# Expert gate and up weights loaded as 512 features by 1024 columns and used in two half-chunks, in a 256-token two-block transformer on one core

## The chip, the cores and the metric

The kernel runs on one core of one Trainium2 chip. The metric is device time in microseconds (us), the median of the runs of one kernel. All data are 32-bit floats.

## The reference, cut to what matters

The program takes 256 tokens of 1024 features through a first block (attention and a linear recurrence) and then through a second block of two layers; the second layer ends in a mixture of eight experts. Each token goes to two of the eight, and expert `e` computes, for the rows `x` routed to it,

```
y = (silu(x @ w_gate[e]) * (x @ w_up[e])) @ w_down[e]
```

with `w_gate` and `w_up` of 1024 by 3584 and `w_down` of 3584 by 1024. The results come back weighted by the router's gate and are added to the tokens. A final normalisation ends the program. The three matrices of one expert are 44 MB, and all eight experts are computed in full, so this part reads 352 MB from memory.

## The kernel before

Only the expert stage, `experts_first` (L2668), and the function that names its loads, `expert_weight` (L2651), matter here. The stage takes up to 96 routed rows per expert. They are split in 64 "wide" rows and 32 "narrow" rows, so that the TensorE array of 128 columns holds two copies of the wide rows (one half for gate, one for up) or four copies of the narrow rows (two quarters for gate, two for up).

**Loads.** SyncE (SP) issues all weight loads in one order, 21 per expert, 2 MB each: `expert_weight(a, e, i)` gives load `i`. Loads 0 to 13 are gate and up by turns: load `2c` is gate and `2c + 1` is up, each with all 1024 features of the 512 output columns of chunk `c` (`NC` = 7 chunks). In memory such a load has rows of 2 KB. Loads 14 to 20 are `w_down`, 512 rows of 1024 columns, in rows of 4 KB. They go into a ring of `SLOTS` = 7 slots. Load `n` may start when load `n - 7` has been used: SP waits at L2698 for the counter `weights_used`, and TensorE raises that counter from the first matmul that follows the use. The first seven loads are planned in `program` (L3161) and issued before the stage starts.

**TensorE's order.** The order of the work is written out by hand at the end of the TensorE program (from L2799). For each expert:

- `chunk(e, c, ...)` (L2724) for the seven chunks. It first waits for the two loads, and from the third chunk on for `hid64` and `hid32`, which say that VectorE has emptied the accumulator bank that chunk `c - 2` used. Then L2737 does the wide rows: eight blocks of 128 features, each one gate and one up matmul of 512 columns, which accumulate in the two halves of one bank. Then L2745 does the narrow rows: eight blocks, each four matmuls of 256 columns, into the four quarters of another bank. In the trace each matmul of the program is two TensorE instructions, so a chunk is a run of 32 wide ones and a run of 64 narrow ones.
- Between the chunks stand `turn_chunk` (L2751), which transposes the 96 by 512 hidden rows of a finished chunk (L2760, 4 instructions), and, for chunks 0 and 1, `scatter` (L2765), which spreads the last expert's result over the tokens (L2772, 4 instructions). Chunks 0 and 1 are turned together after chunk 2.
- `gather` (L2707) picks the next expert's rows, the last chunk is turned, and seven `down(e, c)` (L2778) follow. Each uses one load: 16 wide instructions (L2785) and 32 narrow ones (L2794), with two waits ahead of them.

**The other engines.** For each chunk ScalarE takes silu of the gate half (L2832, L2836), VectorE multiplies it by the up half (L2888, L2892) and raises `hid64` and `hid32`, and ScalarE copies the transposed rows out (`copy_turned`, L2823, L2825). At the end of an expert both copy the result out (L2843, L2846, L2903, L2906), and VectorE adds the scattered rows to the tokens (`add`, L2871).

If an expert had more than 96 rows, `experts_rest` (L2915) would run more rounds behind a flag; it uses the same loads.

Of the kernel before, what the change touches and what calls it, by code (L numbers as in the profile page):

```python
# [24 lines left out]
P = 128  # L25
SEQ = 256
NT = SEQ // P
DM = 1024
KD = DM // P
BANK = 512  # L30
# [2617 lines left out]
LOADS = 3 * NC  # L2648


def expert_weight(a, e, i):  # L2651
    w_gate, w_up, w_down = (a[n][0] for n in ("moe_w_gate_2", "moe_w_up_2", "moe_w_down_2"))
    if i < 2 * NC:
        c = i // 2
        return (w_gate, w_up)[i % 2][e, :, c * BANK:(c + 1) * BANK].rearrange("(k p) n -> p k n", p=P)
    c = i - 2 * NC
    return w_down[e, c * BANK:(c + 1) * BANK, :].rearrange("(k p) n -> p k n", p=P)


def slot_of(core, i):  # L2660
    return core.moe_slots[i % SLOTS]


def expert_slot(core, i):
    return core.ring[:, slot_of(core, i), :].rearrange("p (k n) -> p k n", n=BANK if i < 2 * NC else DM)


def experts_first(core, a, r, xn, gain):  # L2668
# [19 lines left out]
    with Phase(core, "places_ready", "gathered", "xg_ready", "gate64", "up64", "gate32", "up32", "silu64", "silu32",  # L2688
# [13 lines left out]
        def _(pe):  # L2702
# [4 lines left out]
            def gather(e, release):  # L2707
                x = (NC * e) % 2
                pe.wait_ge(places_ready, e + 1)
                if e:  # L2710
                    pe.wait_ge(hid64, NC * e - 1)
                    pe.wait_ge(hid32, NC * e - 1)
                for j, bank in enumerate((wide_out[x], narrow_out[x])):
                    for k in range(4):
                        rows = slice((4 * j + k) * P, (4 * j + k + 1) * P)
                        for tt in range(NT):
                            mm = pe.matmul(bank[:, k * FIRST:(k + 1) * FIRST], xn[:, tt, rows], place[e % 2][:, tt, :],  # L2717
                                           start=(tt == 0), stop=(tt == NT - 1))
                            if release:
                                mm.then_inc(core.weights_used, release)  # L2720
                                release = 0
                    pe.transpose(bank[0:FIRST, 384:512], gated[e % 2][:, j, :], ident).then_inc(gathered, 1)

            def chunk(e, c, release):  # L2724
                g = NC * e + c
                out, narrow = wide_out[g % 2], narrow_out[g % 2]
                if c == 0:
                    pe.wait_ge(xg_ready, e + 1)
                if g >= 2:
                    pe.wait_ge(hid64, g - 1)  # L2730
                    pe.wait_ge(hid32, g - 1)
                landed(e, 2 * c)
                landed(e, 2 * c + 1)
                w = [expert_slot(core, 2 * c), expert_slot(core, 2 * c + 1)]
                for k in range(KD):
                    for n, half in enumerate((lower, upper)):
                        mm = pe.matmul(out[half, :], xgT[:, k, 0:64], w[n][:, k, :], start=(k == 0), stop=(k == KD - 1))  # L2737
                        if release:
                            mm.then_inc(core.weights_used, release)
                            release = 0  # L2740
                        if k == KD - 1:
                            mm.then_inc((gate64, up64)[n], 1)
                for k in range(KD):
                    for q in range(4):
                        mm = pe.matmul(narrow[quarter[q], 0:256], xgT[:, k, 64:96],  # L2745
                                       w[q // 2][:, k, (q % 2) * 256:(q % 2 + 1) * 256], start=(k == 0), stop=(k == KD - 1))
                        if k == KD - 1 and q == 1:
                            mm.then_inc(gate32, 1)
                mm.then_inc(up32, 1)

            def turn_chunk(e, c, release):  # L2751
                g = NC * e + c
                pe.wait_ge(hid64, g + 1)
                pe.wait_ge(hid32, g + 1)
                if c >= 2:
                    pe.wait_ge(hidT_ready, g - 1)
                elif e:
                    pe.wait_ge(added, 4 * e)
                for k in range(4):
                    mm = pe.transpose(turn_out[c % 2][:, k * P:(k + 1) * P], hid[g % 3][:, k * P:(k + 1) * P], ident)  # L2760
                    if release and k == 0:
                        mm.then_inc(core.weights_used, release)
                mm.then_inc(turned, 1)

            def scatter(e, tt, release, banks):  # L2765
                if tt == 0:
                    pe.wait_ge(ys_by_vector, e + 1)
                    pe.wait_ge(ys_by_scalar, e + 1)
                elif banks is turn_out:
                    pe.wait_ge(added, 4 * e + 2)  # L2770
                for half in range(2):
                    mm = pe.matmul(banks[half][:, :], spreadT[e % 2][0:FIRST, tt * P:(tt + 1) * P],  # L2772
                                   ys[0:FIRST, half * BANK:(half + 1) * BANK], start=True, stop=True)
                    if release and half == 0:
                        mm.then_inc(core.weights_used, release)
                mm.then_inc(scattered, 1)

            def down(e, c):  # L2778
# [3 lines left out]
                for k in range(4):  # L2782
                    first, last = c + k == 0, c == NC - 1 and k == 3
                    for n, half in enumerate((lower, upper)):
                        mm = pe.matmul(y_wide[half, :], hidT[:, 4 * c + k, 64:128], w[:, k, n * BANK:(n + 1) * BANK],  # L2785
                                       start=first, stop=last)
                        if c and k + n == 0:
                            mm.then_inc(core.weights_used, 1)
                if c == NC - 1:
                    mm.then_inc(down64, 1)  # L2790
                for k in range(4):
# [7 lines left out]
            gather(0, 0)  # L2799
# [17 lines left out]
            scatter(NE - 1, 0, 1, turn_out)  # L2817
            scatter(NE - 1, 1, 0, wide_out)

        @block.scalar  # L2820
        def _(act):
            for e in range(NE):
# [4 lines left out]
                for c in range(NC):  # L2827
# [9 lines left out]
                    if c == 2:  # L2837
                        copy_turned(0)
                    if c >= 2:
                        copy_turned(c - 1)  # L2840
                copy_turned(NC - 1)
# [8 lines left out]
        def _(dve):  # L2850
# [30 lines left out]
            for e in range(NE):  # L2881
                for c in range(NC):
                    g = NC * e + c
                    dve.wait_ge(silu64, g + 1)
                    dve.wait_ge(up64, g + 1)
                    if g >= 3:
# [9 lines left out]
                    if c < 2 and e:  # L2896
                        add(e - 1, c, turn_out)
# [17 lines left out]
def experts_rest(core, a, r, xn, gain):  # L2915
# [11 lines left out]
    ys = take(DM)  # L2927
    spread_now = take(SEQ)
    used0, landed0 = core.moe_used, list(core.moe_landed)
    slot = lambda i: expert_slot(core, i)  # L2930
    rounds = range(2)

    with Alone(core, "places_ready", "spread_turned", "spread_copied", "gathered", "gathered_copied", "gate_ready",
# [6 lines left out]
        def _(sp):  # L2940
            def load(e, i, n):
                sp.wait_ge(core.weights_used, e * LOADS + (used0 + n * NE * LOADS + i - SLOTS + 1))
                if not isinstance(e, int):
                    sp.sem_inc(slots_granted, 1)
                sp.dma_start(slot(i), expert_weight(a, e, i)).then_inc(core.landed[slot_of(core, i)], 16)

            with when(sp, r.flag):
                for n in rounds:
# [167 lines left out]
def program(nc, a, out, constants):  # L3116
    ctx = ExitStack()
    with ctx:
# [191 lines left out]
```

## Time and profile before

| what | value |
|---|---|
| median of 3 runs | 1999.93 us (1999.01 to 2001.07) |
| time of the profiled execution | 2004.52 us |
| its span, first to last instruction | 2002.7 us |
| TensorE (PE) matmul busy | 1937.7 us, 97% of the span |
| weight load of TensorE (PEld) busy | 968.5 us, 48% |
| VectorE (DVE) busy | 428.2 us, 21% |
| ScalarE (ACT) busy | 287.9 us, 14% |
| memory read | 473.64 MB, 239 GB/s over the span |
| expert stage, first wide matmul to last add | 997.32 us to 1986.95 us |

How to read it: the profiled execution is one run, so a sum of row durations is set against its span; the median of the timed runs is 4.6 us below its time. A busy TensorE includes matmuls that overlap, because two (or four) run side by side in the array's column groups, so the length of a run of matmuls is read from the start of its first one to the start of what follows, not from the duration of one.

### The profile page before, as it was taken

The page shows a single profiled execution, that of the slowest core. Times are in us where ns is not written, and L with a number is a line of the kernel's source. Part 1 is how long each engine was busy: PE and PEld are TensorE (multiplying, and loading weights), DVE is VectorE, ACT ScalarE, POOL GpSimd, SP SyncE. Part 2 cuts the span into 40 slices and gives each one's busy share as a digit, 9 for nine tenths or more (in the row PEclk, how much of TensorE's full clock was granted, in tenths as well). Part 3 has the DMA queues.
Part 4 walks back from the last instruction along what each step waited for, and adds up shares of the span by engine and source line. Part 5 has one row for each costly group of instructions (what it writes and reads, how often), then busy time and mean ns, then how long its engine had stood idle before and what let it go on. Part 6 is the DMA issues. An engine that isn't in the chain of part 4 may idle for free. (4 is left out here: it accounts for less than half of the span.)

```text
span 2002.7 us, 29431 instructions
## 1 busy us (share of the span) xinstructions
PE 1937.7 (97%) x13248; PEld 968.5 (48%) x13248; DVE 428.2 (21%) x871; ACT 287.9 (14%) x566; POOL 32.8 (2%) x46
## 2 busy tenths in 40 slices
PE   7999999999999999999799999999999999999996
PEld 4486654457644454577544343443434434344342
DVE  2633323213410000234311110201101011010111
ACT  1210220222210000333110010100101011010110
POOL 0100000001000000010000000000000000000000
PEclk9999999999999999999799999999999999999998
DMA  9732226443144343443389999999999999999990
GB/s 273 241 133 86 85 94 228 138 143 127 43 145 149 112 161 100 171 168 110 112 317 380 335 366 367 339 376 336 371 345 358 380 328 378 342 362 376 330 378 26
DMA packets 220304, 481.00 MB, mean 240 GB/s; under 512 B 14316, under 2 KB 27244, under 8 KB 220045
## 3 DMA queue, kind: packets, MB, share of 16 engines
q1 hardware_dynamic: 213472, 472.02, 64.9%
q10 hardware_dynamic: 6702, 7.03, 1.2%
q8 instruction: 108, 1.77, 0.4%
q14 instruction: 22, 0.18, 0.0%
HBM read 473.64 MB, written 5.38 MB: 239 GB/s over the span
## 5 line engine op out<-in xcount | busy, mean ns | idle before, releaser
L1288 PE MATMUL bank<-ring,work 128*128 128x512 f32 (+4 forms) x1632 | 673.4, 571 | 18.5 <-ACT work L1502 3.6
L1288 PEld LDWEIGHTS bank<-ring,work 128*128 128x128 f32 x1632 | 306.1, 192 | 357.6 <-issue 324.3
L2737 PE MATMUL bank<-ring,work 128*64 128x512 f32 x1792 | 396.9, 595 | 0.8 <-DVE work L2868 0.8
L2737 PEld LDWEIGHTS bank<-ring,work 128*64 128x64 f32 x1792 | 123.7, 137 | 244.6 <-issue 243.5
L2745 PE MATMUL bank<-ring,work 128*32 128x256 f32 x3584 | 205.0, 380 | 0.0
L2785 PE MATMUL bank<-ring,work 128*64 128x512 f32 x896 | 204.6, 598 | 0.0
L2745 PEld LDWEIGHTS bank<-ring,work 128*32 128x32 f32 x3584 | 110.8, 110 | 112.7 <-issue 45.4
L2888 DVE TENSOR_TENSOR work<-work,bank 64x512 f32<-64x512 f32 x56 | 38.7, 692 | 375.3 <-ACT work L2832 375.3
L2785 PEld LDWEIGHTS bank<-ring,work 128*64 128x64 f32 x896 | 59.3, 136 | 117.0 <-issue 117.0
L2794 PE MATMUL bank<-ring,work 128*32 128x256 f32 x1792 | 108.3, 382 | 0.0
L2832 ACT ACTIVATE work<-bank 64x512 f32<-64x512 f32 x56 | 33.0, 589 | 397.1 <-PE bank L2737 397.1
L2794 PEld LDWEIGHTS bank<-ring,work 128*32 128x32 f32 x1792 | 52.5, 109 | 74.3 <-issue 45.4
L2892 DVE TENSOR_TENSOR work<-work,bank 32x256 f32<-32x256 f32 x112 | 46.9, 418 | 151.3 <-ACT work L2836 150.6
L2903 DVE COPY work<-bank 64x512 f32<-64x512 f32 x8 | 5.5, 693 | 288.8 <-PE bank L2785 288.8
L2843 ACT COPY work<-bank 64x512 f32<-64x512 f32 x8 | 4.6, 581 | 285.6 <-PE bank L2785 285.6
L2836 ACT ACTIVATE work<-bank 64x256 f32<-64x256 f32 x56 | 21.1, 376 | 168.3 <-PE bank L2745 168.3
L2448 DVE SCALAR_TENSOR_TENSOR work<-bank,work 128x512 f32<-128x512 f32 (+1 forms) x12 | 8.5, 707 | 142.0 <-PE bank L1288 142.0
L2825 ACT COPY work<-bank 128x512 f32<-128x512 f32 x56 | 32.0, 587 | 34.5 <-PE bank L2760 34.5
L2717 PE MATMUL bank<-work 128*128 128x96 f32 x256 | 33.7, 291 | 2.7 <-DVE work L2858 2.7
L2760 PE MATMUL bank<-work 128*128 128x128 f32 x224 | 34.5, 283 | 0.8 <-issue 0.8
L2717 PEld LDWEIGHTS bank<-work 128*128 128x128 f32 x256 | 33.1, 209 | 2.8 <-DVE work L2858 2.8
L1300 PEld LDWEIGHTS bank<-work 128*128 128x128 f32 x224 | 26.3, 141 | 13.7 <-issue 13.2
(343 smaller groups left out, 1209.1 us busy)
## 6 DMA issues: line engine op xcount, KB each, us to landing
ring<-in_moe_w_gate SPq DMA_DIRECT2D x56, 2048.0 KB, 10.1
ring<-in_moe_w_up SPq DMA_DIRECT2D x56, 2048.0 KB, 8.8
ring<-in_moe_w_down SPq DMA_DIRECT2D x56, 2048.0 KB, 12.6
ring<-in_w_in SPq DMA_DIRECT2D x20, 2048.0 KB, 8.1
ring<-in_w_out SPq DMA_DIRECT2D x6, 2048.0 KB, 8.9
ring<-in_dense_w_gate SPq DMA_DIRECT2D x5, 2048.0 KB, 8.5
ring<-in_dense_w_up SPq DMA_DIRECT2D x5, 2048.0 KB, 7.8
ring<-in_dense_w_down SPq DMA_DIRECT2D x5, 2048.0 KB, 7.9
```

What stands on the lines that cost most here:

```text
L1288: mm = pe.matmul(banks(j)[:, 0:width], x[:, k0 + kt, tt * P:(tt + 1) * P], w[:, kt, c0:c0 + width], start=first and n == 0, stop=last and ...
L1300: mm = pe.transpose(core.banks(j)[:, n * P:(n + 1) * P], src[:, tt, k * P:(k + 1) * P], core.ident)
L2717: mm = pe.matmul(bank[:, k * FIRST:(k + 1) * FIRST], xn[:, tt, rows], place[e % 2][:, tt, :], start=(tt == 0), stop=(tt == NT - 1))
L2737: mm = pe.matmul(out[half, :], xgT[:, k, 0:64], w[n][:, k, :], start=(k == 0), stop=(k == KD - 1))
L2745: mm = pe.matmul(narrow[quarter[q], 0:256], xgT[:, k, 64:96], w[q // 2][:, k, (q % 2) * 256:(q % 2 + 1) * 256], start=(k == 0), stop=(k == ...
L2760: mm = pe.transpose(turn_out[c % 2][:, k * P:(k + 1) * P], hid[g % 3][:, k * P:(k + 1) * P], ident)
L2785: mm = pe.matmul(y_wide[half, :], hidT[:, 4 * c + k, 64:128], w[:, k, n * BANK:(n + 1) * BANK], start=first, stop=last)
L2794: mm = pe.matmul(y_narrow[quarter[q], 0:256], hidT[:, 4 * c + k, 0:32], w[:, k, q * 256:(q + 1) * 256], start=first, stop=last)
L2825: nc.scalar.copy(hidT[:, 4 * c:4 * c + 4, :], turn_out[c % 2][:, :].rearrange("p (k t) -> p k t", t=P)) .then_inc(hidT_ready, 1)
L2832: nc.scalar.activation(sil[g % 2][upper, 0:BANK], wide_out[g % 2][lower, :], ACT.Silu).then_inc(silu64, 1)
L2888: dve.tensor_tensor(hid[g % 3][upper, :], sil[g % 2][upper, 0:BANK], wide_out[g % 2][upper, :], ALU.mult) .then_inc(hid64, 1)
L2892: last = dve.tensor_tensor(hid[g % 3][0:32, (q - 2) * 256:(q - 1) * 256], sil[g % 2][quarter[q], BANK:BANK + 256], narrow_out[g % 2][quart ...
```

## The change

It changes the shape of loads 0 to 11 of each expert and the order of the matmuls that use them. Chunks 0 to 5 are taken as three pairs (`PAIRS` = 3). For pair `q`, loads `4q` and `4q + 1` are gate and up with features 0 to 511 of the pair's 1024 columns, and loads `4q + 2` and `4q + 3` the same with features 512 to 1023; each is 2 MB as before, in rows of 4 KB. Chunk 6 keeps its old two loads. `chunk` gets a list of feature blocks (`ks`) and its loads, and does the wide run and the narrow run for these blocks only: the first half of chunk `2q`, the first half of `2q + 1`, then the second halves of both. Their two accumulator banks stay open from the first half to the second. The turns and scatters are placed anew between the halves, and ScalarE's copies and VectorE's adds follow that order. The release of used slots is collected in `pending` and hung on the next matmul (`give_back`). `experts_rest` keeps the old loads by `chunk_weight` and `chunk_slot`; the first seven loads in `program` take the new shape.

```diff
 def expert_weight(a, e, i):
...
+    if i < WIDE:
+        k0, c0 = (i % 4) // 2 * (DM // 2), i // 4 * DM
+        return (w_gate, w_up)[i % 2][e, k0:k0 + DM // 2, c0:c0 + DM].rearrange("(k p) n -> p k n", p=P)
     if i < 2 * NC:
-        c = i // 2
-        return (w_gate, w_up)[i % 2][e, :, c * BANK:(c + 1) * BANK].rearrange("(k p) n -> p k n", p=P)
+        return (w_gate, w_up)[i % 2][e, :, (NC - 1) * BANK:].rearrange("(k p) n -> p k n", p=P)
...
-            def chunk(e, c, release):
+            def chunk(e, c, ks, loads):
+
                 g = NC * e + c
                 out, narrow = wide_out[g % 2], narrow_out[g % 2]
                 if c == 0:
                     pe.wait_ge(xg_ready, e + 1)
-                if g >= 2:
+                if g >= 2 and ks[0] == 0:
                     pe.wait_ge(hid64, g - 1)
                     pe.wait_ge(hid32, g - 1)
-                landed(e, 2 * c)
-                landed(e, 2 * c + 1)
-                w = [expert_slot(core, 2 * c), expert_slot(core, 2 * c + 1)]
-                for k in range(KD):
-                    for n, half in enumerate((lower, upper)):
-                        mm = pe.matmul(out[half, :], xgT[:, k, 0:64], w[n][:, k, :], start=(k == 0), stop=(k == KD - 1))
...
+                w, c0 = [], 0 if c == NC - 1 else c % 2 * BANK
+                for i in loads:
+                    landed(e, i)
+                    w.append(expert_slot(core, i))
+                for n, k in enumerate(ks):
+                    at = k if c == NC - 1 else n
+                    for m, half in enumerate((lower, upper)):
+                        mm = pe.matmul(out[half, :], xgT[:, k, 0:64], w[m][:, at, c0:c0 + BANK], start=(k == 0), stop=(k == KD - 1))
+                        give_back(mm)
                         if k == KD - 1:
-                            mm.then_inc((gate64, up64)[n], 1)
-                for k in range(KD):
+                            mm.then_inc((gate64, up64)[m], 1)
+                for n, k in enumerate(ks):
+                    at = k if c == NC - 1 else n
                     for q in range(4):
-                        mm = pe.matmul(narrow[quarter[q], 0:256], xgT[:, k, 64:96],
-                                       w[q // 2][:, k, (q % 2) * 256:(q % 2 + 1) * 256], start=(k == 0), stop=(k == KD - 1))
...
+                        q0 = c0 + (q % 2) * 256
+                        mm = pe.matmul(narrow[quarter[q], 0:256], xgT[:, k, 64:96], w[q // 2][:, at, q0:q0 + 256],
+                                       start=(k == 0), stop=(k == KD - 1))
...
             for e in range(NE):
-                for c in range(NC):
-                    chunk(e, c, 1 if c == 0 and e else 2 if c in (1, 2) and not e else 0)
-                    if c < 2:
-                        if e:
-                            scatter(e - 1, c, 2, turn_out)
-                    else:
-                        if c == 2:
-                            turn_chunk(e, 0, 2)
-                            turn_chunk(e, 1, 0)
-                        else:
-                            turn_chunk(e, c - 1, 2)
+                for q in range(PAIRS):
+                    first, rest = range(KD // 2), range(KD // 2, KD)
+                    chunk(e, 2 * q, first, (4 * q, 4 * q + 1))
+                    if q:
+                        turn_chunk(e, 2 * q - 1)
+                    if q == 0 and e:
+                        scatter(e - 1, 0, turn_out)
+                    chunk(e, 2 * q + 1, first, (4 * q, 4 * q + 1))
+                    pending[0] += 2
+                    if q == 0 and e:
+                        scatter(e - 1, 1, turn_out)
+                    chunk(e, 2 * q, rest, (4 * q + 2, 4 * q + 3))
+                    chunk(e, 2 * q + 1, rest, (4 * q + 2, 4 * q + 3))
+                    pending[0] += 2
+                    turn_chunk(e, 2 * q)
+                chunk(e, NC - 1, range(KD), (WIDE, WIDE + 1))
+                pending[0] += 2
+                turn_chunk(e, NC - 2)
                 if e + 1 < NE:
-                    gather(e + 1, 0)
-                turn_chunk(e, NC - 1, 0)
+                    gather(e + 1)
+                turn_chunk(e, NC - 1)
                 for c in range(NC):
                     down(e, c)
...
             for e in range(NE):
                 for c in range(NC):
                     g = NC * e + c
+                    if c == 0 and e:
+                        add(e - 1, 0, turn_out)
+                        add(e - 1, 1, turn_out)
                     dve.wait_ge(silu64, g + 1)
...
         for i in range(SLOTS):
-            w = a[("moe_w_gate_2", "moe_w_up_2")[i % 2]][0, 0]
-            c = i // 2
-            core.add_weights(w[:, c * BANK:(c + 1) * BANK].rearrange("(k p) n -> p k n", p=P), KD, BANK, slot=core.moe_slots[i])
+            core.add_weights(expert_weight(a, 0, i), 4, DM, slot=core.moe_slots[i])
```

## Rows read from the trace of the kernel before

**Rows 1.** The page: busy time of each engine.

```profile
PE 1937.7 (97%) x13248; PEld 968.5 (48%) x13248; DVE 428.2 (21%) x871; ACT 287.9 (14%) x566; POOL 32.8 (2%) x46
```

**Rows 2.** Busy time by stretch: start:end, length, engines, granted clock, DMA share, GB/s.

```profile
1333.50:1365.50 32.00, 32.00 (x288) 11.78 (x286) 1.25 (x3) 1.15 (x3) 0.00 (x0) 1.00 1.03 374
1100.00:1960.00 860.00, 859.20 (x7489) 354.39 (x7483) 119.01 (x244) 84.44 (x168) 0.00 (x0) 1.00 0.96 354
```

**Rows 3.** Waits of PE, 1000 to 1990 us, longest: total, times, longest one.

```profile
PE bank L2772 <- DVE work L2906: 1.0, 1, 1.0
```

**Rows 4.** Waits of SP's queue, 1000 to 1990 us.

```profile
SPq L2699 <- PE bank L2760: 408.7, 40, 10.7
SPq L2699 <- PE bank L2785: 246.0, 42, 10.0
```

**Rows 5.** Timeline of PE, first expert: start, length, line, count.

```profile
1007.93 7.09 PE L2737 MATMUL bank<-ring,work 128*64 128x512 f32 x32
1014.95 3.66 PE L2745 MATMUL bank<-ring,work 128*32 128x256 f32 x64
1018.54 7.09 PE L2737 MATMUL bank<-ring,work 128*64 128x512 f32 x32
```

**Rows 6.** Timeline of PE, seventh expert: turns among chunks, then the downs.

```profile
1771.74 1.10 PE L2760 MATMUL bank<-work 128*128 128x128 f32 x8
1772.77 7.09 PE L2737 MATMUL bank<-ring,work 128*64 128x512 f32 x32
...
1783.38 0.66 PE L2760 MATMUL bank<-work 128*128 128x128 f32 x4
1783.96 7.09 PE L2737 MATMUL bank<-ring,work 128*64 128x512 f32 x32
...
1821.71 3.65 PE L2785 MATMUL bank<-ring,work 128*64 128x512 f32 x16
1825.30 1.93 PE L2794 MATMUL bank<-ring,work 128*32 128x256 f32 x32
1827.16 3.65 PE L2785 MATMUL bank<-ring,work 128*64 128x512 f32 x16
...
1848.96 1.51 PE L2785 MATMUL bank<-ring,work 128*64 128x512 f32 x6
```

**Rows 7.** Timeline of PE's weight loads (PEld) in one down.

```profile
1327.13 0.14 PEld L2785 LDWEIGHTS bank<-ring,work 128*64 128x64 f32 x2 [0.29 <-issue]
...
1329.28 0.14 PEld L2785 LDWEIGHTS bank<-ring,work 128*64 128x64 f32 x2 [0.29 <-issue]
1330.23 1.45 PEld L2794 LDWEIGHTS bank<-ring,work 128*32 128x32 f32 x32 [0.81 <-issue]
```

**Rows 8.** Timeline of all engines about one chunk, fourth expert.

```profile
1412.66 7.09 PE L2737 MATMUL bank<-ring,work 128*64 128x512 f32 x32
...
1423.27 0.66 PE L2760 MATMUL bank<-work 128*128 128x128 f32 x4
1423.37 0.38 ACT L2836 ACTIVATE work<-bank 64x256 f32<-64x256 f32 x1 [3.00 <-PE bank L2745]
1423.78 0.85 DVE L2892 TENSOR_TENSOR work<-work,bank 32x256 f32<-32x256 f32 x2 [2.69 <-ACT work L2836]
```

**Rows 9.** Timeline about the end of the third expert's downs.

```profile
1364.92 0.86 DVE L2906 COPY work<-bank 32x256 f32<-32x256 f32 x2 [1.19 <-PE bank L2794]
```

**Rows 10.** Timeline of SP: issue of the up load of chunk 4, fourth expert.

```profile
1389.07 0.37 SPq L2699 DMA_DIRECT2D ring<-in_moe_w_up  x1
```

**Rows 11.** DMA issues, 1377 to 1413 us, the slowest kind: median us to landing.

```profile
ring<-in_moe_w_down SPq DMA_DIRECT2D x1, 2048.0 KB, 13.6
```

**Rows 12.** DMA rate in 40 slices, 1333 to 1365 us (2 KB rows).

```profile
GB/s 415 271 215 399 397 379 410 410 381 294 394 364 376 397 404 356 358 387 402 394 407 394 312 300 404 407 402 392 392 335 358 389 399 402 407 387 315 340 402 404
```

**Rows 13.** DMA rate in 40 slices, 1413 to 1436 us (4 KB rows in most).

```profile
GB/s 175 118 249 395 402 410 399 406 417 374 395 417 410 413 406 406 399 406 427 378 164 235 335 378 435 406 378 442 435 399 413 442 392 435 427 378 442 399 406 150
```

More of the change, by code:

```diff
@@ L2648, with chunk_weight @@
 LOADS = 3 * NC
+PAIRS = NC // 2
+WIDE = 4 * PAIRS
 def expert_weight(a, e, i):
     w_gate, w_up, w_down = (a[n][0] for n in ("moe_w_gate_2", "moe_w_up_2", "moe_w_down_2"))
+    if i < WIDE:
+        k0, c0 = (i % 4) // 2 * (DM // 2), i // 4 * DM
+        return (w_gate, w_up)[i % 2][e, k0:k0 + DM // 2, c0:c0 + DM].rearrange("(k p) n -> p k n", p=P)
     if i < 2 * NC:
-        c = i // 2
-        return (w_gate, w_up)[i % 2][e, :, c * BANK:(c + 1) * BANK].rearrange("(k p) n -> p k n", p=P)
+        return (w_gate, w_up)[i % 2][e, :, (NC - 1) * BANK:].rearrange("(k p) n -> p k n", p=P)
     c = i - 2 * NC
     return w_down[e, c * BANK:(c + 1) * BANK, :].rearrange("(k p) n -> p k n", p=P)
+def chunk_weight(a, e, i):
+    if i >= 2 * NC:
+        return expert_weight(a, e, i)
+    c = i // 2
+    return a[("moe_w_gate_2", "moe_w_up_2")[i % 2]][0, e, :, c * BANK:(c + 1) * BANK].rearrange("(k p) n -> p k n", p=P)
 def slot_of(core, i):
@@ L2664, in expert_slot, with chunk_slot @@
 def expert_slot(core, i):
+    return core.ring[:, slot_of(core, i), :].rearrange("p (k n) -> p k n", n=BANK if WIDE <= i < 2 * NC else DM)
+def chunk_slot(core, i):
     return core.ring[:, slot_of(core, i), :].rearrange("p (k n) -> p k n", n=BANK if i < 2 * NC else DM)
@@ L2705, in landed, with give_back, gather @@
                 pe.wait_ge(core.landed[s], landed0[s] + 16 * (3 * e + i // SLOTS))
-            def gather(e, release):
+            pending = [0]
+            def give_back(ins):
+                if pending[0]:
+                    ins.then_inc(core.weights_used, pending[0])
+                    pending[0] = 0
+            def gather(e):
                 x = (NC * e) % 2
@@ L2749, in chunk, with turn_chunk @@
-                mm.then_inc(up32, 1)
-            def turn_chunk(e, c, release):
+                        q0 = c0 + (q % 2) * 256
+                        mm = pe.matmul(narrow[quarter[q], 0:256], xgT[:, k, 64:96], w[q // 2][:, at, q0:q0 + 256],
+                                       start=(k == 0), stop=(k == KD - 1))
+                        if k == KD - 1 and q % 2 == 1:
+                            mm.then_inc((gate32, up32)[q // 2], 1)
+            def turn_chunk(e, c):
                 g = NC * e + c
@@ L2760, in turn_chunk, with scatter @@
                     mm = pe.transpose(turn_out[c % 2][:, k * P:(k + 1) * P], hid[g % 3][:, k * P:(k + 1) * P], ident)
-                    if release and k == 0:
-                        mm.then_inc(core.weights_used, release)
+                    give_back(mm)
                 mm.then_inc(turned, 1)
-            def scatter(e, tt, release, banks):
+            def scatter(e, tt, banks):
                 if tt == 0:
@@ L2773, in scatter @@
                                    ys[0:FIRST, half * BANK:(half + 1) * BANK], start=True, stop=True)
-                    if release and half == 0:
-                        mm.then_inc(core.weights_used, release)
+                    give_back(mm)
                 mm.then_inc(scattered, 1)
@@ L2786, in down @@
                                        start=first, stop=last)
-                        if c and k + n == 0:
-                            mm.then_inc(core.weights_used, 1)
+                        give_back(mm)
                 if c == NC - 1:
@@ L2797, in down @@
                     mm.then_inc(down32, 1)
-            gather(0, 0)
+                pending[0] += 1
+            gather(0)
             for e in range(NE):
-                for c in range(NC):
-                    chunk(e, c, 1 if c == 0 and e else 2 if c in (1, 2) and not e else 0)
-                    if c < 2:
-                        if e:
-                            scatter(e - 1, c, 2, turn_out)
-                    else:
-                        if c == 2:
-                            turn_chunk(e, 0, 2)
-                            turn_chunk(e, 1, 0)
-                        else:
-                            turn_chunk(e, c - 1, 2)
+                for q in range(PAIRS):
[16 more added lines that the diff above has]
+                turn_chunk(e, NC - 2)
                 if e + 1 < NE:
-                    gather(e + 1, 0)
-                turn_chunk(e, NC - 1, 0)
+                    gather(e + 1)
+                turn_chunk(e, NC - 1)
                 for c in range(NC):
                     down(e, c)
-            scatter(NE - 1, 0, 1, turn_out)
-            scatter(NE - 1, 1, 0, wide_out)
+            scatter(NE - 1, 0, turn_out)
+            scatter(NE - 1, 1, wide_out)
         @block.scalar
@@ L2836, in _ @@
                     nc.scalar.activation(sil[g % 2][upper, BANK:BANK + 256], narrow_out[g % 2][lower, 0:256], ACT.Silu)                      .then_inc(silu32, 1)
-                    if c == 2:
-                        copy_turned(0)
-                    if c >= 2:
+                    if c == NC - 1:
+                        copy_turned(NC - 2)
+                        copy_turned(NC - 1)
+                    elif c % 2:
                         copy_turned(c - 1)
-                copy_turned(NC - 1)
+                        if c < NC - 2:
+                            copy_turned(c)
                 act.wait_ge(down64, e + 1)
@@ L2895, in _ @@
                     last.then_inc(hid32, 1)
-                    if c < 2 and e:
-                        add(e - 1, c, turn_out)
                     if c == 3 and e + 1 < NE:
@@ L2929, in experts_rest @@
     used0, landed0 = core.moe_used, list(core.moe_landed)
[L2930 removed]
+    slot = lambda i: chunk_slot(core, i)
     rounds = range(2)
@@ L2944, in load @@
                     sp.sem_inc(slots_granted, 1)
-                sp.dma_start(slot(i), expert_weight(a, e, i)).then_inc(core.landed[slot_of(core, i)], 16)
+                sp.dma_start(slot(i), chunk_weight(a, e, i)).then_inc(core.landed[slot_of(core, i)], 16)
             with when(sp, r.flag):
```

9 lines of the change are left out of this document (1 added, 8 removed).

## The prediction

> **What bounds the kernel now.** I read the page first: matmuls fill 97% of the span [rows 1]. That alone says little, as overlapping matmuls are counted as busy, so I went on to the expert stage, which the change touches. In its middle 860 us TensorE is busy for 859.20 us at a granted clock of 1.00, the 2.4 GHz level; the DMA share is 0.96 [rows 2]. Two engines look full, and the question is which one waits for the other. The waits tell: from 1000 to 1990 us the longest wait of TensorE is 1.0 us, once, for VectorE, and none is for a transfer [rows 3]. SP's queue waits for TensorE to give slots back, 654.7 us in its two longest groups [rows 4]. So the transfers follow TensorE, and the stage is as long as TensorE's runs of matmuls.
>
> Next comes what such a run costs, from start to start. In the first expert two chunks follow each other with no turn between: 1007.93 to 1018.54, 10.61 us, of which the wide run takes 7.02 and the narrow run 3.59 [rows 5]. Inside a wide run two instructions come every 0.43 us (1327.13 to 1329.28 is five steps) [rows 7]. Thirty-two would take 6.88 us at that pace, and the run takes 7.02, so there is no room in it for a hidden wait.
>
> **The half-chunk has a price in this trace.** The change issues exactly as many matmuls as before. What it changes for TensorE is the length of the runs: a half-chunk is four feature blocks, 16 wide and 32 narrow instructions. That is what one `down` is, in the same shapes. Five downs take 1821.71 to 1848.96, 27.25 us, 5.45 us each, 3.59 wide and 1.86 narrow [rows 6]. Two halves thus cost 2 x 5.45 = 10.90 us where a chunk costs 10.61: **0.29 us more per chunk**. The reason can be seen: halving the wide run saves 7.02 - 3.59 = 3.43 us for 16 instructions, 0.214 each, and leaves 3.59 - 3.43 = 0.16 us that a run costs however short. The narrow run gives (3.59 - 1.86) / 32 = 0.054 each and leaves 0.13 us. In the weight loads the same shows as a hole of 0.81 us ahead of the first narrow one, where within the wide run the hole is 0.29 us [rows 7]: at a change from two column groups to four the next weights are not loaded beside the matmuls that are still running.
>
> The Trainium skill, "TensorEngine Tiling (Array Packing)", Key Properties, says that changing the tiling mode drains the array; the row above shows that. "TensorE: Matmul & The Clock Gate", Single matmul latency, gives a matmul that cannot overlap its neighbour a constant of about 166 ns when warm. As an estimate from that page, 104 such drains would cost 17.3 us where the rows give 14.9. The rows decide.
>
> **The sum.**
> - Paired chunks: six of seven per expert, eight experts, 48. 48 x 0.29 = +13.9 us, all on TensorE, which has nothing to hide it.
> - Turns: chunks 0 and 1 are now turned together in 1.03 us (1771.74 to 1772.77); apart, each takes 0.58 (1783.38 to 1783.96) [rows 6]. After the change none of these two stand side by side: 2 x 0.58 - 1.03 = 0.13 us per expert, +1.0 us. The number of scatters, gathers and other turns stays, and so does the number of stretches that they interrupt.
> - Waits added to TensorE: two `landed` per second half. A narrow run followed by four waits (third chunk, from 1014.95 to 1018.54) takes 3.59 us, the same as one followed by a turn or by two waits [rows 5]. I take 0 for satisfied waits; the bound above is what a down's two waits could hold, and those are in the 5.45 already.
> - Waits that could come true. A narrow run's end is followed by silu 0.10 us later and the last multiply ends at 1424.63, 1.36 us after 1423.27 [rows 8]. The nearest user, the turn of chunk `2q`, comes a half-chunk (5.45 us) later; first halves and the turn of `2q + 1` come as late or later. The scatter now comes after a half-chunk, not a chunk: the copies it reads run from 1364.92 to 1365.78 [rows 9] and start on the last down's end, as the silu above does on a narrow run's; 1 us against 5.45 us of cover. VectorE's four adds stand ahead of the first multiply, which now comes a full pair later. Cost 0; without cover each would show its excess once per pair.
> - Transfers: SP issues the same 21 loads in the same order and slots come back at the same steps, every 10.9 us by two. A load now has about 23 us: the up load issued at 1389.07 is used at 1412.66 [rows 8, 10]. The slowest kind lands in 13.6 us [rows 11]. Rows of 4 KB may land faster or slower; within these 10 us TensorE does not see it, so 0. Late beyond that, it would be the next half-chunk that waits.
> - The first seven loads: used long after they land; 0.
>
> Sum: 13.9 + 1.0 = **+14.9 us**. On the profiled execution (span 2002.7, time 2004.52) that is a span near 2017.6. Its time stood 4.6 us above the median, so for the median I add to 1999.93: **2014.8 us**, slower by 0.75%.
>
> **Rivals.**
> *No change.* The cost of a run's start might belong to the downs (their accumulators, their `hidT` input) and not to the switch. Then two halves cost 10.61 and only the turns remain: 1999.93 + 1.0 = 2000.9. Against it: the full chunk's own rest, 7.02 - 32 x 0.214 = 0.17 and 3.59 - 64 x 0.054 = 0.13, is the same as the downs'. Chance 0.05.
>
> *Faster: the transfers set the pace after all.* It speaks for it that the DMA share is 1.03 in the stretch of downs, when gate and up are fetched in rows of 2 KB [rows 2]. There the slices between the dips read about 400 GB/s [rows 12], and with mostly 4 KB rows 410 to 420 [rows 13]. The change moves 8 x 12 x 2.097 = 201 MB to longer rows: 503 us at 400, 479 at 420, 24 us less. If TensorE's pace hung on that, the time would be 1999.93 + 14.9 - 24 = 1991. It decides only if TensorE waits for loads somewhere; no wait shows it [rows 3]. The Trainium skill's first page, "Trainium Kernel Development and Optimization", Performance Expectations, warns that matmul busy time is a bad metric as matmuls are pipelined, which is why I rest on starts. Chance 0.04.
>
> *Slower still: a new wait.* The tightest new cover is that of the loads. If the 4 KB rows of 512 features landed so unevenly that one took over 23 us, each step of a pair would wait for the excess; one microsecond in each of the 48 load steps is 48 us, a time near 2063, and a tenth of that 2020. Demand stays at 354 GB/s [rows 2], below the 400 that full slices show. Chance 0.05.
>
> That the loads do not really come in 4 KB pieces would change the transfers alone, and no number above.
>
> **How the numbers follow.** The forecast has 0.86. Its bounds: 0.27 to 0.30 us per chunk by reading error of 0.01 us on each start, and 0.10 to 0.16 per pair of turns, give +13.8 to +15.7; the runs scatter by 1 us on both sides. That is 2013 to 2017. I widen for the price of the new mixture of runs, which no row shows, by a fifth of the sum on each side: 2010 to 2020. The rest lies in the other cases. About 0.2% (4 us) is what a measurement can tell from no change; +14.9 is well beyond it. Faster 0.04, same 0.06, slower 0.90.
>
> **What would show it.** In the changed kernel's timeline: wide runs of 16 that start 3.59 us before their narrow run, narrow runs of 32 of 1.86, single turns of 0.58, the downs unchanged; the number of matmul instructions the same; TensorE still without waits for loads; SP still waiting for slots. Wrong would be halves of 5.3 us (no switch cost), PE holes with a DMA or VectorE behind them (a new wait), or shorter instructions inside the runs (transfers had slowed them).

## The result, and the profile after

The changed kernel takes 2018.24 us (median of 4 runs, 2017.84 to 2018.82), beside 2000.5 us before (4 runs, 1999.01 to 2002.49): a ratio of 1.0079, 95% interval 1.0066 to 1.0092. By that ratio it is slower by 0.8%, some 16 us (13 to 18), where +14.9 was forecast; the two medians lie 17.7 us apart.

The profiled execution took 2018.47 us with a span of 2016.6, against 2004.52 and 2002.7. These spans hold the stages ahead of the experts too, which shift by a few microseconds from one execution to the next. So from here on the measure is the **expert stage by itself**: from the start of its first wide matmul to the start of the last scatter, both read from TensorE's timeline, before and then after:

```profile
997.32 7.09 PE L2737 MATMUL bank<-ring,work 128*64 128x512 f32 x32 [0.84 <-DVE work L2868]
1981.93 3.70 PE L2772 MATMUL bank<-work 96*128 96x512 f32 x8 [0.99 <-DVE work L2906]
996.51 3.65 PE L2764 MATMUL bank<-ring,work 128*64 128x512 f32 x16 [0.84 <-DVE work L2901]
1996.17 3.70 PE L2797 MATMUL bank<-work 96*128 96x512 f32 x8 [0.99 <-DVE work L2940]
```

Before it is 997.32 to 1981.93, 984.61 us; after it is 996.51 to 1996.17, 999.66 us. The stage has grown by **15.05 us**; 14.9 were worked out.

What moved and what did not is best read in the order of the prediction. First the page of the changed kernel, its engines and its largest DMA queue (packets, MB, share):

```profile
PE 1952.7 (97%) x13248; PEld 958.7 (48%) x13248; DVE 426.2 (21%) x871; ACT 288.7 (14%) x566; POOL 33.7 (2%) x46
q1 hardware_dynamic: 164320, 472.02, 63.1%
```

TensorE has the same 13248 matmul instructions as in [rows 1] and is busy for 15 us more. The queue moved the same 472.02 MB in 164320 packets where the page of before has 213472: the loads do come in longer pieces. Its busy time by stretch, in the same two stretches as [rows 2]:

```profile
1333.50:1365.50 32.00, 32.00 (x286) 11.69 (x284) 0.00 (x0) 0.00 (x0) 0.00 (x0) 1.00 1.01 390
1100.00:1960.00 860.00, 859.19 (x7368) 341.43 (x7368) 119.04 (x244) 85.13 (x168) 0.00 (x0) 1.00 0.92 351
```

Over the 860 us the DMA engines are busy for 0.92 of the time where it was 0.96. That is not the slower demand (351 GB/s for 354): the kernel with grouped runs below, which has the same loads, reads 0.92 at 354 GB/s. In the stretch of downs the rate is 390 GB/s where it was 374; the grouped kernel has 378 there, so that difference is not the row length alone. The transfers got cheaper, and it buys nothing: TensorE is as full as it was (859.19 of 860 us), and gets through 7368 matmuls in that time where it got through 7489. The waits of TensorE and then the two longest groups of SP, over the stage:

```profile
PE bank L2797 <- DVE work L2940: 1.0, 1, 1.0
PE bank L2764 <- DVE work L2901: 0.8, 1, 0.8
PE bank L2786 <- issue: 0.8, 1, 0.8
```

```profile
SPq L2717 <- PE bank L2786: 315.2, 32, 11.1
SPq L2717 <- PE bank L2764: 259.3, 24, 36.2
```

No wait for a transfer came up, and none for the moved turns, scatters and adds: the 1.0 us is the one of [rows 3], and both waits of 0.8 us stood in the trace of before as well: one is the start of the stage, the other stands ahead of the last turn of the last expert, where no `gather` lies between the two last turns. SP still waits for slots, as in [rows 4]. So the time lies inside TensorE's runs. Its timeline in the fourth expert, then downs of the same expert:

```profile
1384.35 3.65 PE L2764 MATMUL bank<-ring,work 128*64 128x512 f32 x16
1387.93 1.93 PE L2772 MATMUL bank<-ring,work 128*32 128x256 f32 x32
1389.80 3.65 PE L2764 MATMUL bank<-ring,work 128*64 128x512 f32 x16
1393.38 1.93 PE L2772 MATMUL bank<-ring,work 128*32 128x256 f32 x32
1395.25 0.66 PE L2786 MATMUL bank<-work 128*128 128x128 f32 x4
1395.83 3.65 PE L2764 MATMUL bank<-ring,work 128*64 128x512 f32 x16
...
1462.58 3.65 PE L2809 MATMUL bank<-ring,work 128*64 128x512 f32 x16
1466.16 1.93 PE L2817 MATMUL bank<-ring,work 128*32 128x256 f32 x32
1468.03 3.65 PE L2809 MATMUL bank<-ring,work 128*64 128x512 f32 x16
```

A half-chunk takes 1384.35 to 1389.80, 5.45 us, and the next one 5.45 to its turn. That is the down's 5.45 (1462.58 to 1468.03), to the hundredth, and the downs are what they were in [rows 6]. The chunk of 10.61 us in [rows 5] has become 10.90. The single turn takes 0.58 us (1395.25 to 1395.83), and there are no double ones left. Where the 0.29 us sits is in the weight loads at the change from the wide to the narrow run and back:

```profile
1427.46 0.14 PEld L2764 LDWEIGHTS bank<-ring,work 128*64 128x64 f32 x2 [0.29 <-issue]
1428.41 1.45 PEld L2772 LDWEIGHTS bank<-ring,work 128*32 128x32 f32 x32 [0.81 <-issue]
1430.28 0.20 PEld L2764 LDWEIGHTS bank<-ring,work 128*64 128x64 f32 x4 [0.41 <-issue]
```

The hole of 0.81 us that [rows 7] showed in a down stands now in the middle of each paired chunk too.

### The profile page after: what moved, and what is told of

Read it like the earlier page. It is cut to its first block and busy times, and to the rows that moved or that the text cites. A ratio compares the mean times of both kernels' runs of the same rounds, so it can differ in the third digit from the quotient of the medians.

```text
span 2016.6 us, 29472 instructions
## 1 busy us (share of the span) xinstructions
PE 1952.7 (97%) x13248; PEld 958.7 (48%) x13248; DVE 426.2 (21%) x871; ACT 288.7 (14%) x566; POOL 33.7 (2%) x46
## 3 DMA queue, kind: packets, MB, share of 16 engines
q1 hardware_dynamic: 164320, 472.02, 63.1%
## 5 line engine op out<-in xcount | busy, mean ns | idle before, releaser
L2764 PE MATMUL bank<-ring,work 128*64 128x512 f32 x1792 | 407.5, 598 | 0.8 <-DVE work L2901 0.8
L2764 PEld LDWEIGHTS bank<-ring,work 128*64 128x64 f32 x1792 | 119.4, 136 | 235.0 <-issue 234.0
L2772 PE MATMUL bank<-ring,work 128*32 128x256 f32 x3584 | 214.9, 382 | 0.0
L2809 PE MATMUL bank<-ring,work 128*64 128x512 f32 x896 | 204.6, 598 | 0.0
L2772 PEld LDWEIGHTS bank<-ring,work 128*32 128x32 f32 x3584 | 105.8, 109 | 143.4 <-issue 84.4
L2809 PEld LDWEIGHTS bank<-ring,work 128*64 128x64 f32 x896 | 59.3, 136 | 117.0 <-issue 117.0
L2817 PE MATMUL bank<-ring,work 128*32 128x256 f32 x1792 | 108.3, 382 | 0.0
L2817 PEld LDWEIGHTS bank<-ring,work 128*32 128x32 f32 x1792 | 52.5, 109 | 74.3 <-issue 45.4
L2908 DVE TENSOR_TENSOR work<-work,bank 128x512 f32<-128x512 f32 x32 | 20.6, 684 | 90.3 <-PE bank L2797 90.3
## 6 DMA issues: line engine op xcount, KB each, us to landing
ring<-in_moe_w_down SPq DMA_DIRECT2D x56, 2048.0 KB, 12.9
```

Source lines behind the costliest of these rows:

```text
L2764: mm = pe.matmul(out[half, :], xgT[:, k, 0:64], w[m][:, at, c0:c0 + BANK], start=(k == 0), stop=(k == KD - 1))
L2817: mm = pe.matmul(y_narrow[quarter[q], 0:256], hidT[:, 4 * c + k, 0:32], w[:, k, q * 256:(q + 1) * 256], start=first, stop=last)
L2908: dve.tensor_tensor(h[:, tt, cols], h[:, tt, cols], banks[half][:, :], ALU.add).then_inc(added, 1)
```

## Experiments

The theory: each change of column grouping (two groups of 64 columns, four of 32, or the whole 128) starts a run that costs TensorE about 0.145 us in the mean, and the change adds 104 of them: 96 by splitting the runs and 8 by parting the double turns. The rivals: the shape of the loads costs TensorE something; or what is new about the half-chunks does (two accumulator banks open at once, more waits). All stage lengths below are measured as above, in the profiled execution of each kernel; the ratios are to the kernel before, timed on the same chip.

### Halves without the new loads

The kernel before, with its loads, order and waits; only the six paired chunks are done in two halves each.

```diff
-                for k in range(KD):
-                    for n, half in enumerate((lower, upper)):
...
-                for k in range(KD):
-                    for q in range(4):
...
+                step_k = KD // (2 if c < NC - 1 else 1)
+                for k0 in range(0, KD, step_k):
+                    for k in range(k0, k0 + step_k):
+                        for n, half in enumerate((lower, upper)):
...
+                    for k in range(k0, k0 + step_k):
+                        for q in range(4):
```

> The kernel before with its old loads and its old order, but each of the six paired chunks is done as wide run, narrow run, wide run, narrow run of half the length. Theory (each run of one column grouping costs about 0.145 us to start): 4 runs more per pair, 96 in all, +13.8 us, about +0.7% on the kernel before; wide starts 3.59 us ahead of the narrow ones, halves of 5.45 us. Rival (the load shape, or two banks left open over other chunks, is what costs): nothing of that is in here, so within 2 us of the kernel before, halves of 5.3 us.

Measured: ratio 1.0057 (1.0042 to 1.0073), 2014.31 us beside 2003.11 for the kernel before in the same set. The stage runs from 993.10 to 1991.59, 998.49 us, **+13.88** against +13.8 expected. Its timeline in the fourth expert:

```profile
1391.39 3.65 PE L2739 MATMUL bank<-ring,work 128*64 128x512 f32 x16
1394.98 1.93 PE L2747 MATMUL bank<-ring,work 128*32 128x256 f32 x32
1396.84 3.65 PE L2739 MATMUL bank<-ring,work 128*64 128x512 f32 x16
```

Halves of 5.45 us, with old loads, one chunk at a time and one accumulator bank pair open. None of what the rivals name is in this kernel, and all but 1.2 us of the rise in the stage is there.

### Quarters: the dose

The same edit with `KD // 4`: runs of 8 wide and 16 narrow instructions.

> As the run with halves, but in quarters: runs of 8 wide and 16 narrow instructions. Theory: 6 runs more per paired chunk, 288 in all, 288 x 0.1435 = +41 us, +2.1%, three times the halves' rise. Rival (a one-off cost per chunk, as of an extra wait or a late bank): the same rise as with halves, or none.

Measured: ratio 1.02 (1.0181 to 1.022), 2042.24 us beside 2003.11. The stage runs from 993.60 to 2019.76, 1026.16 us, **+41.55** against +41 expected.

```profile
1406.29 1.94 PE L2739 MATMUL bank<-ring,work 128*64 128x512 f32 x8
1408.16 1.07 PE L2747 MATMUL bank<-ring,work 128*32 128x256 f32 x16
1409.16 1.94 PE L2739 MATMUL bank<-ring,work 128*64 128x512 f32 x8
```

A quarter takes 2.87 us (1406.29 to 1409.16), four of them 11.48 where the whole chunk took 10.61. 288 starts cost 41.55 us, 0.144 each; the 96 of the halves cost 13.88, 0.145 each. The price goes with the number of starts, not with the chunk.

### The new loads without the short runs

The changed kernel with its loads and its half-contracted banks; but in each half step both chunks' wide runs come first, then both narrow runs. A half step now waits for its two loads once, not once per chunk. Turns are done two together after the first half step of the next pair (for the last pair, after chunk 6). The diff is against the changed kernel.

```diff
-            def chunk(e, c, ks, loads):
...
+            def chunks(e, cs, ks, loads):
...
+                for c in cs:
...
+                    for k in ks:
+                        for m, half in enumerate((lower, upper)):
...
+                for c in cs:
...
+                    for k in ks:
+                        for q in range(4):
...
-                    chunk(e, 2 * q, first, (4 * q, 4 * q + 1))
-                    if q:
-                        turn_chunk(e, 2 * q - 1)
+                    chunks(e, (2 * q, 2 * q + 1), first, (4 * q, 4 * q + 1))
...
+                    if q:
+                        turn_chunk(e, 2 * q - 2)
+                        turn_chunk(e, 2 * q - 1)
```

> The changed kernel with its new loads, its half-contracted banks left open and its waits, but in each half step the wide runs of both chunks come first and then both narrow runs; turns are done two together. Theory: run starts fall to 33 per expert, against 48 in the changed kernel and 35 before, so 16 fewer than before in all, -2.3 us against the kernel before (about 1998) and some 17 us below the changed kernel; a wide run that goes over from one bank and chunk to the next shows no gap. Rival (load shape, open banks or more waits cost): stays 10 us or more above the kernel before. Rival (longer rows speed TensorE up): 1990 or below.

Measured: ratio 0.9988 (0.9974 to 1.0001), 2000.53 us beside 2003.11 for the kernel before in the same set. The stage runs from 996.09 to 1977.91, 981.82 us: **-2.79** against the kernel before and -17.84 against the changed one.

```profile
1399.35 7.09 PE L2764 MATMUL bank<-ring,work 128*64 128x512 f32 x32
1406.37 3.66 PE L2774 MATMUL bank<-ring,work 128*32 128x256 f32 x64
1409.96 7.09 PE L2764 MATMUL bank<-ring,work 128*64 128x512 f32 x32
```

Each run of 32 wide instructions is 16 for one chunk and 16 for the next, into another bank; it takes 7.02 us, as in a whole chunk of before [rows 5]. Loads in rows of 4 KB and two open banks are both in here, and the 15 us are gone, so neither of them costs. The 96 added waits of the changed kernel are not in here, nor in any other of these variants, and the sum has to settle them: of its 15.05 us the halves alone account for 13.88 and the parted turns for 1.0 [rows 6], which leaves some 0.1 us for all 96 (0.4 at most, by the reading error of the turns). Of the 2.79 us gained here 0.44 do not come from starts: the wait ahead of the last expert's last turn was 0.81 us in the kernel before and is 0.37 here, where two turns stand ahead of it and not one. The rest, 2.35 us, is 0.147 for each of the 16 starts. The third rival falls too, that longer rows speed TensorE up: for that the time would have had to come out some 10 us lower.

### Fewer starts in the kernel before

If starts cost, taking some away must pay. Every second down does its narrow run first, so that runs of one kind meet.

```diff
+SNAKE = 0
...
+                def wide_run():
...
+                def narrow_run():
...
+                for run in ((wide_run, narrow_run), (narrow_run, wide_run))[(c + SNAKE) % 2]:
+                    run()
```

> The kernel before, but every second down does its narrow run ahead of its wide run, so that runs of one kind join between neighbouring downs: 8 runs per expert in place of 14. Nothing else differs. Theory: 48 starts fewer, 48 x 0.145 = -7.0 us, -0.35%; wide runs of 32 instructions in 7.0 us. Rival (the gap belongs to each down, its waits and its hidT input, not to the change of column grouping): no change within 1 us.

Measured: ratio 0.9971 (0.9955 to 0.9988), 1994.64 us beside 2003.11. The stage runs from 993.47 to 1971.15, 977.68 us: **-6.93**, against -7.0 expected.

```profile
1443.96 3.65 PE L2794 MATMUL bank<-ring,work 128*64 128x512 f32 x16
1447.55 3.66 PE L2804 MATMUL bank<-ring,work 128*32 128x256 f32 x64
1451.14 7.09 PE L2794 MATMUL bank<-ring,work 128*64 128x512 f32 x32
1458.16 3.66 PE L2804 MATMUL bank<-ring,work 128*32 128x256 f32 x64
```

Two downs' narrow runs joined take 3.59 us (1447.55 to 1451.14), two wide ones 7.02. Between the joined halves lie the second down's two waits and a new load, and they cost nothing that can be read. This is the rival of the prediction that put the gap down to the downs themselves, and it falls.

Between a wide and a narrow run the number of columns streamed changes too, 512 against 256, and no run keeps the two apart. The trace of before has a place where the columns stay the same while the grouping and the number of rows (96 against 128) change, a scatter followed by a wide run, both with 512 columns:

```profile
1375.39 1.98 PE L2772 MATMUL bank<-work 96*128 96x512 f32 x4
1377.31 7.09 PE L2737 MATMUL bank<-ring,work 128*64 128x512 f32 x32
```

The weight loads of a scatter come 0.43 us apart, so four instructions are worth 1.72 us; the wide run starts after 1.92. The 0.20 us left over speak for the grouping. They also say that not every kind of start need cost the same: 0.145 us is a mean, mostly over wide and narrow ones.

### As few starts as the banks allow

The same for the chunks: wide then narrow in the even ones, narrow then wide in the odd ones, turns two together after chunks 3, 5 and 6, and downs that begin narrow and end wide, so that the last one joins the next expert's first chunk.

```diff
+SNAKE = 1
...
+                for run in ((wide_run, narrow_run), (narrow_run, wide_run))[c % 2]:
+                    run()
+                owed[0] += 2
...
-                for c in range(NC):
-                    chunk(e, c, 1 if c == 0 and e else 2 if c in (1, 2) and not e else 0)
...
+                for c in range(NC):
+                    chunk(e, c)
+                    if c < 2 and e:
+                        scatter(e - 1, c, turn_out)
+                    if c in (3, 5, 6):
+                        t = {3: 0, 5: 2, 6: 4}[c]
+                        turn_chunk(e, t)
+                        turn_chunk(e, t + 1)
```

> The kernel before, old loads, with as few run starts as the banks allow: chunks are taken in pairs, wide then narrow for the even one and narrow then wide for the odd one; turns two together after each second chunk; the downs by turns narrow first and wide first, so that the last down's wide run goes over into the next expert's. 24 starts per expert in place of 35 (21 in place of 33 for the first). Theory: 89 starts fewer, 89 x 0.145 = -12.9 us, -0.65%, about 1987 where the kernel before is at 2000; no TensorE wait for VectorE. Rival (the turns placed later make TensorE wait for ScalarE or VectorE): a gain under 6 us, with such waits in the trace. Rival (a run joined across two banks still pays): no gain beyond the -7 us of the downs.

Measured: ratio 0.9935 (0.9921 to 0.9948), 1989.66 us beside 2002.79. The stage runs from 993.77 to 1965.81, 972.04 us: **-12.57**, against -12.9 expected.

```profile
1403.34 7.09 PE L2744 MATMUL bank<-ring,work 128*64 128x512 f32 x32
1410.36 7.11 PE L2753 MATMUL bank<-ring,work 128*32 128x256 f32 x128
1417.40 7.09 PE L2744 MATMUL bank<-ring,work 128*64 128x512 f32 x32
1424.42 1.10 PE L2774 MATMUL bank<-work 128*128 128x128 f32 x8
```

Two chunks take 21.08 us (1403.34 to 1424.42), where they took 21.22. The rest of the gain is in the turns between them, which now come two together, and in the downs. Inside the stage VectorE held TensorE up once, ahead of the last expert's last turn, and for less than before:

```profile
PE bank L2774 <- DVE work L2908: 0.4, 1, 0.4
```

That is 0.37 us for 0.81, as in the grouped kernel. At the end of the stage both engines held it up, and TensorE paid for it twice; the last lines of its timeline, then its busy time there by stretch (the granted clock is the third number from the end):

```profile
1960.48 3.65 PE L2798 MATMUL bank<-ring,work 128*64 128x512 f32 x16
1965.81 5.40 PE L2785 MATMUL bank<-work 96*128 96x512 f32 x8 [1.67 <-DVE work L2922]
```

```profile
1964.00:1968.00 4.00, 2.33 (x7) 0.97 (x6) 1.54 (x3) 1.30 (x3) 0.00 (x0) 0.92 0.00 0
1968.00:1972.00 4.00, 3.20 (x5) 0.94 (x3) 2.05 (x4) 0.00 (x0) 0.00 (x0) 0.66 0.00 0
```

The last down now ends wide, so the copies of the wide rows start only at its end; the scatter waits 1.67 us for them, where the wait of before was 0.99. After that wait the granted clock falls, to a mean of 0.66 in the second stretch, and the eight scatter instructions take 5.40 us, where the same eight before took 3.70. So of the 12.57 us 0.44 come from the shorter wait and 0.68 were lost by the longer one; 12.81 are left for 89 starts, 0.144 each.

### The changed kernel once more

The changed kernel itself, timed beside the one above.

> The changed kernel once more, beside the kernel with fewer starts on the same chip, to have both in one set of runs. Theory: +14.9 us on the kernel before, 0.75%.

Measured: ratio 1.008 (1.0066 to 1.0094), 2017.89 us beside 2002.79. The stage runs from 993.53 to 1993.19: 999.66 us, the same as in its first profile to the hundredth, though it started 3 us earlier. What differed between these two executions lay outside the stage.

### The end of the last expert

The kernel with the fewest starts, with the last expert's downs beginning wide and ending narrow.

```diff
-                for run in ((wide_run, narrow_run), (narrow_run, wide_run))[(c + SNAKE) % 2]:
+                for run in ((wide_run, narrow_run), (narrow_run, wide_run))[(c + (SNAKE if e < NE - 1 else 0)) % 2]:
```

> As the kernel with the fewest starts, but the downs of the last expert begin and end as before (wide first, narrow last), so that the copies of the last result start early again. There the last scatter waited 1.67 us and ran 5.40 us with the granted clock at 0.66 in its second half, where before it waited 0.99 us and ran 3.70 us at 1.00. Theory: both come back, 0.7 + 1.7 = 2.4 us less than that kernel, about -15 us or -0.76% on the kernel before. Rival (the low clock at the end does not hang on the longer wait): the wait shrinks, the scatter keeps its 5.4 us, some -13.6 us.

Measured: ratio 0.9922 (0.9905 to 0.994), 1988.94 us beside 2003.62. The stage runs from 994.20 to 1965.55, 971.35 us, -13.26, and behind it:

```profile
1962.62 1.93 PE L2808 MATMUL bank<-ring,work 128*32 128x256 f32 x32
1965.55 3.70 PE L2785 MATMUL bank<-work 96*128 96x512 f32 x8 [0.99 <-DVE work L2922]
```

```profile
1964.00:1968.00 4.00, 3.01 (x18) 1.32 (x11) 1.28 (x3) 0.72 (x2) 0.00 (x0) 1.00 0.00 0
```

The wait is back at 0.99 us, the scatter at 3.70 us and the clock at 1.00 through it (from 1968.00 to 1969.20, where the scatter ends, it is 1.00 as well): 0.69 us in the stage and 1.70 behind it. In the whole time those 2.4 us cannot be told from the kernel above (the intervals of the two ratios overlap); the trace shows them. By its stage this is the fastest kernel here, in its timed runs 0.78% below the one before, and it keeps the old loads.

## Why the prediction was right

**The bound.** It held that transfers follow TensorE. The changed kernel made the transfers cheaper (the DMA engines busy for 0.92 of the time where it was 0.96) and TensorE's runs are no shorter for it: 3.59 and 1.86 us, as in the downs of before. The kernel with grouped runs shows it from the other side: with the new loads and nearly the old number of runs (33 for 35 per expert) the time is the old time.

**The price of a half-chunk.** It was read from the downs, as 5.45 us, before there was a half-chunk; the trace after has 5.45. The halves alone gave 13.88 us for the 13.9 of the sum, and the quarters three times that.

**The turns.** +1.0 us was forecast for the parted double turns. The stage of the changed kernel is 15.05 - 13.88 = 1.2 us above that of the halves alone, which keeps the double turns. That is 0.146 us for each of the eight, inside the 0.10 to 0.16 that the prediction allowed for reading error. All 104 starts together cost 15.05 / 104 = 0.145 us each, as in the halves.

**The waits and the transfers costed at nothing.** None came true, and the added waits that were satisfied left between nothing and some 0.1 us in all, as the 1.2 us above are given to the turns whole or in part. The nearest cover can be read after: in the pair shown above, the last multiply of the first chunk runs from 1390.31 to 1391.16, and its turn comes at 1395.25, 4.1 us later. TensorE's list of waits has no new line for a transfer or for VectorE.

**The number.** 2014.8 was forecast for the median and 2018.24 measured, in the range of 2010 to 2020. It is in there by some luck: the terms and the scatter of the runs alone gave 2013 to 2017, and the widening that took it in was meant for the price of the runs, which needed none of it. The stage gives 15.05 of the rise. The other 3.3 us do not show in the two profiled executions, which outside the stage took 1019.91 us before and 1018.81 after. What moves by as much, and was costed at 1 us of scatter, is the base: the prediction added to a median of 1999.93 from three runs, and the same kernel before gave 2000.5 with one run more and 2002.79, 2003.11 and 2003.62 in the other sets. Beside 2002.79 the changed kernel was 15.1 us higher.

**The price of a start.** The runs give 0.144 to 0.147 us: 41.55 / 288 with the quarters, 13.88 / 96 with the halves, 6.93 / 48 with the joined downs, and with the 0.44 us of the shorter wait taken off, 2.35 / 16 with the grouped runs and (13.26 - 0.44) / 89 in the fastest kernel. Runs joined across two banks, two chunks or two downs in one grouping take 7.02 us for 32 wide instructions, as one chunk does, though inside them the matmuls go to and fro between the two halves of the array. The Trainium skill, "TensorEngine Tiling (Array Packing)", Key Properties, says of the cause that a change of tiling mode drains the array and a change of tile does not; these runs agree. The Trainium skill, "TensorE: Matmul & The Clock Gate", Single matmul latency, has a constant of 166 ns for a single bf16 matmul; as an estimate from that page the change would have cost 17.3 us, where 15.05 were measured.

**The rivals.** "No change" fell with the halves and the joined downs, "faster by transfers" with the grouped runs, and "slower still" has no wait to show.

## What to carry to other kernels

When an engine's queue never waits, more efficient transfers are worth nothing, and the question about an edit is what it adds to that engine's own instruction stream. On TensorE count the runs between changes of column grouping as well as the matmuls: here each cost 0.145 us in the mean, and ordering neighbouring steps so that runs of one grouping meet took 13 us off without touching a load or a matmul. The price of a step that did not exist yet could be read from another step of the same shape: the downs were half-chunks already.

## What the runs showed of the hardware that was not expected

A wait of 1.67 us ahead of the last scatter, where 0.99 had been harmless, was followed by a granted clock of 0.92 and then 0.66 as means of 4 us stretches; the scatter took 5.40 us for 3.70. The clock did not fall in the wait but behind it, while the scatter ran: it reads 1.00 up to 1967.00, more than a microsecond into the scatter, and 0.50, the 1.2 GHz level, from 1968.00 to 1970.00. With the wait back at 0.99 us the clock stayed at 1.00 through the scatter. That is one execution with the long wait; the eight others here have 0.98 or 0.99 us and a scatter of 3.70. TensorE had also been running a wide run, not a narrow one, ahead of the long wait; which of the two decided was not tried apart.

The second surprise is how exactly the stage repeats: 999.66 us in two executions of the changed kernel. A term of 0.3 us per step could be settled from single profiles, where the timed runs, with intervals of 0.13% and more, leave some 3 us open on either side.
